# First block: tile 0 scored and its first eight experts routed before tile 1 is normalised; next layer's loads, sums and spreads moved

## The edit

Tile 0 is transposed inside the last output product, normalised before the later `GATE2` sums and scored before tile 1's norm. VectorE then finds the best eight experts of the first unit alone (`first_eight`), and GpSimd gathers for those eight; the other eight follow after tile 1's norm. In layer 0 heads 1 to 3 are loaded ahead of the next layer's `SHIFT1` pieces, the next layer's sums come after the first routings, its spreads within later heads, and ScalarE turns to the first gates at head 6 and not at head 5.

```diff
@@ -556,7 +556,7 @@
                 def load_head(head):
                     slot, half = head_half(l, head)
                     src = w_q[:, :, head * BLK:(head + 1) * BLK]
-                    free, given = (slot_free, plain_in) if half == 0 else (ada_free, ada_in)
+                    free, given = (slot_free, plain_in) if half == 0 else (ada_free, slot_in if l == 0 else ada_in)
                     sp.wait_ge(free[slot], 1)
                     sp.sem_inc(free[slot], -1)
                     sp.dma_start(head_weights(l, head), src).then_inc(given[slot], 16)
@@ -566,13 +566,13 @@
                     segment_bias(l + 1, SCALE1)
                     for q in range(ADA_PAIRS):
                         later_piece(l + 1, SCALE1, q)
-                load_head(1)
-                load_head(2)
+                for head in range(1, SLOTS):
+                    load_head(head)
                 if l + 1 < DEPTH:
                     segment_bias(l + 1, SHIFT1)
                     for q in range(ADA_PAIRS):
                         later_piece(l + 1, SHIFT1, q)
-                for head in range(3, EXPERT_HEADS):
+                for head in range(SLOTS, EXPERT_HEADS):
                     load_head(head)
 
 
@@ -770,7 +770,11 @@
 
                 pool.wait_ge(expert_ready, 1)
                 pool.sem_inc(expert_ready, -1)
-                for k in range(12):
+                for k in range(GRP):
+                    u_row(FIRST, k)
+                pool.wait_ge(expert_ready, 1)
+                pool.sem_inc(expert_ready, -1)
+                for k in range(GRP, 12):
                     u_row(FIRST, k)
                 weights_used()
                 u_row(FIRST, 12)
@@ -1066,9 +1070,6 @@
                 spread(mod[:, SHIFT2, :], 2)
                 norm_x_tile(0)
                 evacuate_hT_tile(0, hT, WORK)
-                norm_x_tile(1)
-                act.sem_inc(act_steps, -steps.reset())
-                spread(mod[:, GATE2, :], 2)
 
                 def first_head(t):
 
@@ -1087,6 +1088,9 @@
                         fan(act, key_s_ready)
 
                 first_head(0)
+                norm_x_tile(1)
+                act.sem_inc(act_steps, -steps.reset())
+                spread(mod[:, GATE2, :], 2)
                 evacuate_hT_tile(1, hT, WORK)
                 first_head(1)
                 job = 4
@@ -1131,13 +1135,13 @@
                 query(1)
                 for head in range(2, EXPERT_HEADS):
                     query(head)
-                    if head == 5:
+                    if head == (6 if l + 1 < DEPTH else 5):
                         gate_exp(0)
                         gate_exp(1)
                         gelu(0)
                         gelu(1)
                     key_products(head - 1)
-                    if l + 1 < DEPTH and head == 3:
+                    if l + 1 < DEPTH and head == 6:
                         spread(gain_post[:], 6)
                 key_products(EXPERT_HEADS - 1)
                 act.sem_inc(key_s_ready, 1)
@@ -1730,15 +1734,16 @@
                 pe.sem_inc(mixT_ready, -1)
                 spread(mod[:, SCALE2, :], 0, spread_for_dve)
                 out_rows(2, 0, stop=True)
+                spread(mod[:, SHIFT2, :], 2, spread_for_act)
                 out_rows(1, 1).then_inc(slot_free[1], 1)
-                spread(mod[:, SHIFT2, :], 2, spread_for_act)
                 out_rows(2, 1).then_inc(slot_free[2], 1)
+                turn_h_tile(0, WORK)
                 out_rows(3, 1, stop=True)
 
                 def weights_in(head):
 
                     slot, half = head_half(l, head)
-                    given = plain_in[slot] if half == 0 else ada_in[slot]
+                    given = plain_in[slot] if half == 0 else (slot_in if l == 0 else ada_in)[slot]
                     pe.wait_ge(given, 16)
                     pe.sem_inc(given, -16)
                     return head_weights(l, head)
@@ -1763,16 +1768,13 @@
                         ins = mm(ps[:, 2 * t + 1, c * KEYS:(c + 1) * KEYS], qpT[:, 0, c, tokens], keysT[:, c, :], start=True, stop=True)
                     ins.then_inc(job_done, 1)
 
-                turn_h_tile(0, WORK)
                 pe.wait_ge(spread_taken, 1)
                 pe.sem_inc(spread_taken, -1)
-                spread(mod[:, GATE2, :], 2, spread_for_act)
                 w_first = weights_in(0)
                 first_head(0, w_first)
+                spread(mod[:, GATE2, :], 2, spread_for_act)
                 turn_h_tile(1, WORK)
                 first_head(1, w_first)
-                if l + 1 < DEPTH:
-                    spread(mod[:, 0, :], 6, spread_for_dve)
                 job = 4
 
                 def query(head):
@@ -1804,8 +1806,10 @@
                 query(1)
                 for head in range(2, EXPERT_HEADS):
                     query(head)
+                    if l + 1 < DEPTH and head == 2:
+                        spread(mod[:, 0, :], 6, spread_for_dve)
                     key_products(head - 1)
-                    if l + 1 < DEPTH and head == 3:
+                    if l + 1 < DEPTH and head == 6:
                         pe.wait_ge(spread_taken, 1)
                         pe.sem_inc(spread_taken, -1)
                         spread(gain_post, 6, spread_for_act)
@@ -2436,8 +2440,6 @@
                 dve.sem_inc(spread_taken, 1)
                 if l + 1 == DEPTH:
                     dve.sem_inc(post_free, 1)
-                for q in range(1, ADA_PAIRS):
-                    later_part(q, mod[:, GATE2, :])
                 take_mod()
                 first_parts = [(q, segment) for segment in (SCALE1, SHIFT1) for q in range(ADA_PAIRS)] if more else []
 
@@ -2452,26 +2454,34 @@
                         dve.sem_inc(slot_free[SLOTS - 1], 1)
                     add_gated(t, GATE1, h_rows)
                     if t == 0:
+                        later_part(1, mod[:, GATE2, :])
                         take_mod()
-                    normalise_tile(t, mod[:, SCALE2, :], mod[:, SHIFT2, :])
-                    if more:
-                        next_first()
-                        next_first()
+                        normalise_tile(0, mod[:, SCALE2, :], mod[:, SHIFT2, :])
+                        later_part(2, mod[:, GATE2, :])
+                        later_part(3, mod[:, GATE2, :])
+
+                def first_keys(s):      # the first two steps of best_keys
...
+                def second_keys(s):     # its last three steps
...
                 def best_keys(s):
...
+                    first_keys(s)
+                    second_keys(s)
+
+                def best_pairs(p, target=None, part=slice(0, TOPK)):
 
                     v.tensor_tensor(cand[:].rearrange("p (i j) -> p i j", i=TOPK), best[:, 0, :].unsqueeze(2).to_broadcast([P, TOPK, TOPK]),
                                     best[:, 1, :].unsqueeze(1).to_broadcast([P, TOPK, TOPK]), ALU.add).then_inc(dve_steps, 1)
@@ -2503,7 +2513,7 @@
                     dve.wait_ge(dve_steps, steps.next())
                     v.scalar_tensor_tensor(expert_f[:], chosen[:, 0, :], float(KEYS), chosen[:, 1, :], ALU.mult, ALU.add).then_inc(dve_steps, 1)
                     dve.wait_ge(dve_steps, steps.next())
-                    v.tensor_scalar(target if target is not None else expert[:, p, :], expert_f[:], expert_base[:], None, ALU.add).then_inc(expert_ready, 1)
+                    v.tensor_scalar(target if target is not None else expert[:, p, :], expert_f[:, part], expert_base[:], None, ALU.add).then_inc(expert_ready, 1)
 
                 def keys_of(n):
 
@@ -2517,21 +2527,55 @@
                     dve.wait_ge(key_s_ready, 1)
                     dve.sem_inc(key_s_ready, -1)
 
+                def first_eight():
+
+                    head = slice(0, GRP)
+                    v.tensor_copy(half_s[:].rearrange("p h k -> p (h k)"), key_s[:, 0, :, :].rearrange("p h k -> p (h k)")).then_inc(dve_steps, 1)
+                    for s in range(2):
+                        first_keys(s)
+                    pairs = cand[:, 0:GRP * GRP]
+                    v.tensor_tensor(pairs.rearrange("p (i j) -> p i j", i=GRP), best[:, 0, head].unsqueeze(2).to_broadcast([P, GRP, GRP]),
+                                    best[:, 1, head].unsqueeze(1).to_broadcast([P, GRP, GRP]), ALU.add).then_inc(dve_steps, 1)
+                    v.max(top[:, 0, head], pairs).then_inc(dve_steps, 1)
+                    v.max_index(place[:, head], top[:, 0, head], pairs).then_inc(dve_steps, 1)
+                    v.tensor_scalar(numbers[:, 2, head], place[:, head], 3, None, ALU.logical_shift_right).then_inc(dve_steps, 1)
+                    v.tensor_scalar(numbers[:, 3, head], place[:, head], GRP - 1, None, ALU.bitwise_and).then_inc(dve_steps, 1)
+                    v.tensor_copy(numbers_f[:, :, head], numbers[:, :, head]).then_inc(dve_steps, 1)
+                    hot = onehot[:, :, head, head]
+                    v.tensor_tensor(hot, numbers_f[:, 2:4, head].unsqueeze(3).to_broadcast([P, 2, GRP, GRP]),
```

(69 more changed lines are left out.)

## The program it belongs to

```python
def first_block(x, c, ...):                 # x: 256 tokens x 1024, float32
    c_act = silu(c)
    for l in range(2):
        mod = (c_act @ w_ada[l] + b_ada[l])[:, None, :]
        shift1, scale1, gate1, shift2, scale2, gate2 = split(mod, 6)
        h = rms_norm(x, norm1_g[l]) * (1.0 + scale1) + shift1
        mix = ...                           # attention, convolution, pooling of h
        x = x + gate1 * (mix @ w_out[l])
        h2 = rms_norm(x, norm2_g[l]) * (1.0 + scale2) + shift2
        x = x + gate2 * peer_ffn(h2, peer_wq[l], peer_keys[l], peer_u[l], peer_v[l])

def peer_ffn(h, w_q, sub_keys, expert_u, expert_v):
    q = (h @ w_q).reshape(n_tok, 8, 256)                # 8 heads
    s1, s2 = q[..., :128] @ sub_keys[0].T, q[..., 128:] @ sub_keys[1].T
    v1, i1 = top_k(s1, 16)
    v2, i2 = top_k(s2, 16)
    top, pos = top_k(v1[..., :, None] + v2[..., None, :], 16)    # of 256 pairs
    expert = i1 * 128 + i2, taken at pos                # 16 of 16384 per token and head
    gate = softmax(top)
    act = gelu(sum(h * expert_u[expert]))               # one dot for each expert
    return sum(gate * act * expert_v[expert])
# a second block (feed-forwards, a recurrent block, attention) follows
```

## Baseline

| | before |
|---|---|
| median of 3 runs | 2770.76 us (2769.49 to 2771.97) |
| profiled execution, its own time | 2769.46 us |
| span in the profile | 2767.7 us |
| mean granted clock of TensorE | 0.938 |
| TensorE busy | 2414.3 us, 87% of the span |
| VectorE busy | 2047.3 us, 74% |
| GpSimd busy | 1068.9 us, 39% |
| ScalarE busy | 770.1 us, 28% |
| gathers' DMA queue | 147968 packets, 537.84 MB |
| loads' DMA queue | 276126 packets, 273.62 MB |

### Profiler output for the unedited kernel

One profiled execution on the slowest core, in us unless ns is written; L12 is line 12 of the kernel. 1 busy time (PEld: TensorE's weight loads), 2 busy tenths in 40 slices (PEclk: granted clock), 3 DMA queues, 4 the chain that ended last, 5 costly groups with the idle time before them and its releaser, 6 DMA issues. The chain is left out here.

```text
span 2767.7 us, 31616 instructions
## 1 busy us (share of the span) xinstructions
PE 2414.3 (87%) x9982; PEld 1614.7 (58%) x9982; DVE 2047.3 (74%) x3783; ACT 770.1 (28%) x1078; POOL 1068.9 (39%) x1124
## 2 busy tenths in 40 slices
PE   6988888787778999778777779999999999999998
PEld 4665333333335775333333336888878788888787
DVE  7887788787787876887877876667776746655665
ACT  3422011011012321110110113446544444445443
POOL 2326777777772347777777760002000000000000
PEclk9999988888899999889889989999999999999999
DMA  9689999999999789999999996664466656652564
GB/s 347 236 303 394 409 409 410 409 409 410 410 399 356 251 299 389 410 410 410 409 409 410 410 399 208 183 179 120 147 180 185 188 160 182 183 175 69 157 185 137
DMA packets 424192, 812.71 MB, mean 294 GB/s; under 512 B 26024, under 2 KB 262130, under 8 KB 424094
## 3 DMA queue, kind: packets, MB, share of 16 engines
q0 software_dynamic: 147968, 537.84, 49.1%
q1 hardware_dynamic: 276126, 273.62, 31.3%
HBM read 810.32 MB, written 1.05 MB: 293 GB/s over the span
## 5 line engine op out<-in xcount | busy, mean ns | idle before, releaser
L1824 PE MATMUL ps<-weight_ring,arena 128*128 128x512 f32 x1640 | 832.2, 667 | 243.6 <-PEq L1821 147.3
L1824 PEld LDWEIGHTS ps<-weight_ring,arena 128*128 128x128 f32 x1640 | 346.5, 215 | 720.9 <-issue 720.9
L2542 DVE CUSTOM_DVE_ANT_0 arena<-arena,ps 128x1024 f32<-128x1024 f32 x384 | 456.3, 1218 | 166.7 <-DMA arena<-in_peer_u,expert 147.2
L1462 PE MATMUL ps<-hT_pair,w_hi 128*128 128x512 f32 x1312 | 461.3, 396 | 6.7 <-PEq L1852 6.6
L2113 DVE TENSOR_TENSOR ring_lo<-weight_ring,w_hi 128x3072 fp32r<-128x3072 f32 (+1 forms) x102 | 325.4, 3191 | 172.4 <-DVEq L2112 172.4
L759 POOL DMA_INDIRECT weight_ring<-in_peer_v,expert x390 | 372.7, 956 | 120.8 <-issue 67.3
L753 POOL DMA_INDIRECT arena<-in_peer_u,expert x360 | 342.9, 952 | 129.4 <-issue 54.2
L1461 PE MATMUL ps<-hT_pair,ring_lo 128*128 128x256 f32 x1148 | 320.2, 279 | 0.0
L1462 PEld LDWEIGHTS ps<-hT_pair,w_hi 128*128 128x128 f32 x1312 | 240.4, 188 | 56.4 <-issue 9.1
L921 ACT ACTIVATE w_hi<-weight_ring 128x3072 fp32r<-128x3072 f32 (+1 forms) x102 | 267.9, 2627 | 12.1 <-ACTq L920 11.8
L1128 ACT ACTIVATE acts<-dots 128x8 f32<-128x8 f32 x64 | 13.2, 209 | 868.1 <-ACTq L1127 868.0
(11 more groups left out here) (400 smaller groups left out, 3950.8 us busy)
## 6 DMA issues: line engine op xcount, KB each, us to landing
weight_ring<-in_w_ada SPq DMA_DIRECT2D x48, 1024.0 KB, 7.1
weight_ring<-in_ffn_w_gate SPq DMA_DIRECT2D x88, 512.0 KB, 4.0
weight_ring<-in_ffn_w_up SPq DMA_DIRECT2D x88, 512.0 KB, 5.3
weight_ring<-in_ffn_w_down SPq DMA_DIRECT2D x88, 512.0 KB, 5.9
weight_ring<-in_peer_wq SPq DMA_DIRECT2D x16, 1024.0 KB, 9.3
weight_ring<-in_w_in SPq DMA_DIRECT2D x14, 1024.0 KB, 8.1
weight_ring<-in_rg_w_in SPq DMA_DIRECT2D x12, 896.0 KB, 5.2
weight_ring<-in_w_out SPq DMA_DIRECT2D x8, 1024.0 KB, 7.7
```

The lines of the kernel that those rows point to most:

```text
L1462: ins = mm(both, w_high, s_pair, start=(k == 0), stop=last)
L1824: ins = mm(ps[:, 2 * t + c, :], diag[:, k, :], v_place(l, k)[:, c * N:(c + 1) * N], start=False, stop=False, skip_group_check=True)
L2542: ins = v.tensor_tensor_reduce(out=row, in0=row, in1=h_rows(t), scale=1.0, scalar=0.0, op0=ALU.mult, op1=ALU.add, accum_out=dots[:, g, j:j ...
```

## Measured

Run time stayed within half a per cent, up by 0.35%.

| | before | with the change |
|---|---|---|
| median of 12 runs | 2771.40 us | 2780.83 us |
| lowest to highest | 2768.98 to 2772.95 | 2776.06 to 2785.80 |
| profiled execution, its own time | 2769.46 us | 2780.85 us |
| span in the profile | 2767.7 us | 2779.1 us |

The ratio is 1.0035, with a 95% interval of 1.0026 to 1.0044: slower by 9.4 us. The forecast was 2763.5 us.

A forecast was written before the change was run, and what follows sets the result against it. The prediction took the gathers, with the DMA engines full, to bound the expert part of each layer. Its sum was 2770.8 - 9 + 2 = 2763.8 us; it predicted 2763.5 us, range 2753 to 2774.

The forecast's parts named there:

- The DMA idleness ahead of the gathers is filled: Just ahead of the gathers: a first gather some 20 us earlier fills idleness of some 13 us in layer 0.
- Layer 0: about 9 us less: Layer 0's expert part: the earlier first gather fills some 13 us of idleness, 4 to 5 us of new idleness given back.
- The late wait for a used weight block shrinks, as ScalarE waits for the dots one head later: GpSimd, layer 0: its 8.51 us idle wait for a used weight block should shrink; no new size given.
- The strongest other way: Layer 0: places for heads 6 and 7 freed some 14 us later, both layers lose about 2 us, about 2775 us.
- Layer 1: about 2 us more: Layer 1: head products letting in the last gathers start some 2 us later, behind tile 1's later norm.
- The 10 us won at the start of layer 1 are waited away: Layer 1: the first gather's 10 us gain is lost waiting at the gate that TensorE's head products open.

## Looking back

### Why the prediction was wrong

**The main cause.** Part of each layer's gathers land in places that hold the weights of the heads' queries, so they wait until TensorE's head products have used them; these waits are the gates below. Behind the last gate, head 7, come the gathers into the place of `hT`, the transposed activations, and they set when the layer ends: in eight traces of this kernel and its variants the first of them came 14.4 us behind the start of head 7's product (but for one, 16.1 us), and layer 1's last gather came 602.8 to 603.8 us behind it. The forecast saw this gate in layer 1 only. The change brought the first gather 12 to 19 us forward and made head products later: head 4's in layer 0, head 1's and all behind it in layer 1. With the change in layer 1 alone the kernel lost 5.0 us, in layer 0 alone 3.3 us, with the whole change 9.4 us (2780.83 us against 2771.40, where 2763.5 was forecast).

**"The DMA idleness ahead of the gathers is filled": right.** In layer 0 it fell from 16.2 to 2.8 us between 160 and 190 us. But it came back: 11.2 us more of it from 210 to 250 us, and 4.6 us at 140 to 150 us, where the GATE2 sums, now behind tile 0's norm, held the next loads back; in layer 1 it is 17.6 us from 1020 to 1060 us, where it was 3.6.

**"Layer 0: about 9 us less": wrong, the step that failed.** The forecast put the new idleness at 4 to 5 us and let the head products run ahead. In fact head 4's weights came too late. Head 4 is the first whose weights go to a place that the next layer's sums have to free first, and its load stands in one queue behind the four 1 MB pieces of the next layer's `SHIFT1`. The change moved four sums behind the first routing, so these pieces were issued from 175.5 us and not from 154.3. Head 4's load was issued at 188.8 us (184.8 before; 184.6 with the change in layer 0 alone) and took 20.2 us to land instead of 11.0. The last `SHIFT1` piece landed at about 201 us, so ten to twelve of the 20.2 us were the turn of the pieces in the loads' own queue, while the gathers took half of the bandwidth (0.99 MB against 1.06 MB from 190 to 195 us). TensorE waited 11.27 us and head 4 started at 209.28 us instead of 199.62; the later heads caught up more than half of it, and head 7 started 4.1 us late. With the change in layer 0 alone the weights came late in the same way (20.7 us to land, head 4 at 205.57 us), but that trace, the fastest of ten executions, had caught up by head 7.

That lateness of head 4 costs the time is shown by moving five of the next layer's sums ahead of the second routing: head 4 started at 195.57 us without a wait, the gather into `hT` came at 239.78 us instead of 247.12, and the kernel was 3.9 us faster than before the change, where it was 3.3 us slower without that edit; the second eight gathers were even later. How the gain divides between the place freed earlier, the shorter queue and the pause of the gathers was not measured. Holding the first gathers back to 170.0 us, instead of 162.3 (2783.98 us in all), did not bring head 4 forward (209.31 us); its load then took 24.3 us to land.

The Trainium skill's page "DMA: Bandwidth & Descriptors", in "Queues, rings and completion order", says that each DMA engine goes round robin between the queues that have work for it. The trace agrees: before the change, with both queues full from 195 to 206 us, the gathers' queue passed 926 packets and the loads' queue 924. As the packets of the heads' weights were the smaller ones, these were 3.38 MB of gathers and 0.94 MB of weights.

**"The late wait for a used weight block shrinks, as ScalarE waits for the dots one head later": right in outcome, for another reason.** GpSimd's wait behind head 6 fell from 8.51 to 3.14 us. Before the change head 6 itself had waited for its weights: heads 5, 6 and 7 had their loads issued between 188 and 194 us, the loads took 20.3, 29.8 and 39.2 us to land beside the gathers, and the products started at 208.52, 220.84 and 233.12 us, each where its weights had just landed. With the change these three heads had no such wait, and all of them stood behind head 4 instead.

**The strongest other way: near, but by the wrong heads.** It named late places for heads 6 and 7 and 2775 us, with both layers losing about 2 us. It was head 4, the first to need such a place; heads 6 and 7 then ran without a wait for weights.

**"Layer 1: about 2 us more": right in mechanism, too small.** Tile 1's norm now comes behind scoring and first routing, and head 1's product with it. Counted from TensorE's spread of SCALE2, a step ahead of the norms, the transposition of tile 1 came 1.5 us later, as forecast. The other 2.8 us up to head 1's product are TensorE's clock, which the forecast left out. TensorE stood idle for 5.90 us. Then the transposition took 1.94 us for 1.04, at a granted clock of 0.50 (1.2 GHz), and head 0 of tile 1 took 5.85 us for 3.81, at 0.63 on average; before the change both ran at 1.00 (2.4 GHz). The Trainium skill's page "TensorE: Matmul & The Clock Gate", in "HAM oscillation — how this bites in real kernels", warns of such gaps ahead of a burst of products; the trace agrees. With tile 1's norm ahead of the routing the idle time was 2.97 us, the first gather came 4 us later, and the gather into `hT` was back at its old distance from the spread (97.4 us; 97.5 before, 101.8 with the change).

**"The 10 us won at the start of layer 1 are waited away": right.** With the first gathers held back by 11 us, to where they were before the change, the gather into `hT` did not move (101.3 us from the spread).

**What stays open.** Putting tile 1's norm first in both layers gave layer 1 4.4 us back at the gather into `hT` and did not make the kernel faster (2781.09 us). In that execution 1.6 us were lost at layer 0's gather into `hT` and 4.1 us behind the first block, which nothing touched. That untouched stretch differs between all the traces (1108.4 to 1113.3 us), also where layer 1 is as before (1112.0 us), but there is one trace of each kernel, and why it differs was not settled. Putting the norm first in layer 1 alone took the loss from 5.0 to 3.6 us, within the noise. So that layer 1's last gate was late by 4 us is shown, and that this alone is the 5.0 us of the total is not: a part may be the price of routing in two parts.

### What to carry to other kernels

Before pulling a transfer forward, list what lets in the last transfer of the stretch, not the first: here filling 13 us of DMA idleness was worth nothing, since products on another engine opened the last places. When sums or copies free a buffer for a load that TensorE needs, order them by when that load must land, ahead of work that only feeds a queue which will wait later; and look at what stands ahead of that load in its own queue. Here the place was freed 4 us late at most, and the load landed 13 us late. TensorE, given a gap ahead of its chain, paid for the gap and for the slow clock behind it.

### What the runs showed of the hardware

- TensorE pays for a wait a second time, by its clock: behind 5.90 us of idle time 32 products of 128x128 took 5.85 us instead of 3.81 (5.37 and 5.41 in two other kernels), behind 2.97 us still 5.16. Behind 11.27 us in layer 0, head 4 took 9.94 us instead of 7.07.
- Two full DMA queues shared by packets and not by bytes: from 195 to 206 us before the change they passed 926 and 924 packets, 3.38 MB of gathers and 0.94 MB of head weights. From 190 to 195 us with the change, while the loads' queue carried `w_ada` pieces, 272 and 275 packets were 0.99 and 1.06 MB.
- A 1 MB load of weights took 11.0 us to land beside a filling queue of gathers with nothing ahead of it in its own queue, and 20.2 us with `w_ada` pieces ahead of it; up to 411 GB/s passed in all.
- `first_eight`, which routes eight of the sixteen experts, took 4.7 us on VectorE (156.51 to 161.17 us); the full routing took 10.3 us.
